# Scan levels 0 to 5 of a gated recurrence: two products of 64 stationary columns, on two halves of the partitions, in place of one of 128

## The chip, the core and the metric

The kernel runs on one core of a Trainium2 chip. The metric is the device time in microseconds (us) of one execution. A TensorE product (`mm(out, stationary, moving)`) first loads its stationary operand, up to 128 columns on 128 partitions, into the array (a load, PEld in the profile), and then streams the moving operand through it (a multiplication, PE in the profile). The result has one partition for each stationary column and one column for each moving column, and goes to a bank of PSUM. The scan's operands are plain fp32. For these the trace holds two loads and two multiplications per product, so 336 level products are 672 records of either kind.

## What is computed

Two layers run over 256 context and 256 latent tokens. Each has a gated linear recurrence with four heads, scanned in both directions. In the reference's words, for chunks of the sequence:

```python
scores = jnp.einsum('bhtk,bhsk,bhtsk->bhts', qb, kb, jnp.exp(rel))      # rel: -inf where s > t
o = (jnp.einsum('bhts,bhsv->bhtv', scores, vb)
     + jnp.einsum('bhtk,bhkv->bhtv', qb * jnp.exp(b), state))
```

After it come a pooling group, an output projection, a SwiGLU in layer 0 and a top-2-of-8 expert SwiGLU in layer 1.

## The kernel before

A tile is one head on one chunk of 128 tokens. Layer 0 has 16 tiles and layer 1 has 8 (only its latent tokens give scores). The score matrix of a tile (`amat`, 128 keys on the partitions by 128 queries) is put together in levels. `ks` and `qp` hold keys and queries of all tiles, features on the partitions. At level L, with m = 2^L, queries in one half of each block of 2m tokens meet the keys in the other half of the same block. `seg(qp, ti, 1, m, qh)` takes the 64 queries that matter. Line 1561 multiplies all 128 keys of the tile with these 64 queries, into 64 columns of a bank; eight tiles fill a bank. VectorE then copies, under a mask from `level_masks`, only the scores of matching blocks into `amat` (line 1055, `copy_predicated`). For levels 0 to 5 a block of 2m tokens lies wholly in keys 0 to 63 or wholly in keys 64 to 127, so the masked copy reads only the two diagonal quarters of the product. At level 6 (m = 64) only one half of the keys counts, and all 64 queries.

Between two levels VectorE multiplies `ks`, `qp` and the running gate products by the decays of the level (three instructions in `scan` of the VectorE program, all recorded at the helper's line 845), and signals `scan_ready`; it works on further things (`fill`): the low parts of weights (`los`, line 836), the modulation vectors of later steps (`ada`, line 916), gates (line 955). On TensorE each level waits for `scan_ready` and, from level 2 on, for the masked copies of two levels earlier (`lvl_ev`); then come its products, and then `fill(L)`: as a rule one projection block of 24 multiplications of 512 moving columns (lines 1398 to 1400, three for each of 8 steps, operands split into a high and a low part in fp32r). The order on every engine is written out by hand. There are four scans (two layers, two directions), each of seven levels, so 28 level blocks: 14 of 16 tiles and 14 of 8. Products of plain fp32 with other shapes are at lines 1549 (the diagonal, ahead of level 0), 1571 to 1592 (keys and states), 1640 and 1646 (pooling). The start of the kernel has narrow products too: line 1500 has 2 stationary columns, and lines 1509 and 1515 have operands on 2 partitions and on 1. The program builds these with a narrowed form of the array: line 1500 with a form of 128 rows by 32 columns, lines 1509 and 1515 with 32 rows by 128 columns; all others use 128 by 128.

Of the kernel before, what the change touches and what calls it, by code (L numbers as in the profile page):

```python
# [129 lines left out]
def bass_hybrid_trunk(nc, xt, cb_in, vecs, ada_p, ada_t, ws, wp_rows, rw_rows, ms, cf32, masks, out):  # L130
# [8 lines left out]
    with st:  # L139
# [48 lines left out]
        def ar(at, n):  # L188
            return arena[:, at:at + n]
# [4 lines left out]
        qp, ks, amat = ar(a_qp, 2048), ar(a_ks, 2048), ar(a_a, 2048)  # L194
# [92 lines left out]
        SB = [B[0], B[1], B[6], B[7]]  # L287
# [96 lines left out]
        def seg(ap, lo_tile, n_tiles, m, half):  # L384

            return ap[:, lo_tile * 128:(lo_tile + n_tiles) * 128].rearrange(
                "p (s b m) -> p s b m", b=2, m=m)[:, :, half, :]
# [1001 lines left out]
        def _(pe):  # L1389
            nxt = [0]  # L1390
            mm = nc.tensor.matmul
# [4 lines left out]
            def mm3(out, lh, ll, rh, rl, start, stop):  # L1396

                mm(out, lh, rh, start=start, stop=False)  # L1398
                mm(out, lh, rl, start=False, stop=False)  # L1399
                return mm(out, ll, rh, start=False, stop=stop)  # L1400
# [71 lines left out]
            def mixer(l):  # L1472
# [22 lines left out]
                else:  # L1495
# [18 lines left out]
                    for i in range(4):  # L1514
                        mm((B[3], B[4], B[5], B[7])[i][:], ones[0:1, :], c_row[:, 512 * i:512 * (i + 1)],
                           start=True, stop=True).then_inc(c_mm, 1)
# [10 lines left out]
                    for kt in range(KT):  # L1527
# [3 lines left out]
                        for b in range(2 * HEADS):  # L1531
                            bank = B[2 + b] if b < HEADS else SB[b - HEADS]
                            ins = mm3(bank[:], wh[:, b], wl[:, b], u_hi[:, kt, :], u_lo[:, kt, :], kt == 0, kt == KT - 1)
# [7 lines left out]
                def scan(d, fill):  # L1541
                    qh, kh = (1, 0) if d == 0 else (0, 1)
                    pe.wait_ge(scan_ready[l][d], 1)
                    if d == 1:
                        pe.wait_ge(o_ev[l][0], len(outs_ch[l]))
                    for g in range(nt // 4):
                        for t in range(4):
                            ti = TL[4 * g + t]
                            ins = mm(SB[g][:, t * 128:(t + 1) * 128], ks[:, ti * 128:(ti + 1) * 128],  # L1549
                                     q_t[:, ti * 128:(ti + 1) * 128], start=True, stop=True)  # L1550
                        ins.then_inc(diag_mm[l][d], 1)
                    pe.wait_ge(diag_ev[l][d], nt // 4)
                    for L in range(LEVELS):
                        m = 1 << L
                        pe.wait_ge(scan_ready[l][d], L + 1)
                        if L >= 2:
                            pe.wait_ge(lvl_ev[l][d], (L - 1) * (nt // 8))
                        for g in range(nt // 8):
                            for t in range(8):
                                ti = TL[8 * g + t]  # L1560
                                ins = mm(SB[2 * (L % 2) + g][:, t * 64:(t + 1) * 64], ks[:, ti * 128:(ti + 1) * 128],  # L1561
                                         seg(qp, ti, 1, m, qh), start=True, stop=True)
                            ins.then_inc(lvl_mm[l][d], 1)
                        fill(L)

                    pe.wait_ge(scan_ready[l][d], LEVELS + 1)
                    pe.wait_ge(lvl_ev[l][d], LEVELS * (nt // 8))
                    for g in range(3):
                        for hh in range(HEADS):
                            ti = order[d][g] * HEADS + hh  # L1570
                            ins = nc.tensor.transpose(SB[g][:, hh * 128:(hh + 1) * 128], ks[:, ti * 128:(ti + 1) * 128], ident)
                        ins.then_inc(kst_tr, 1)
                    fill("keys")
                    for g in range(3):
                        c = order[d][g]
                        pe.wait_ge(kst_ev, 3 * (2 * l + d) + g + 1)
                        for hh in range(HEADS):
                            ti = c * HEADS + hh
                            ins = mm(SB[(3, 0, 1)[g]][:, hh * 128:(hh + 1) * 128], ks[:, ti * 128:(ti + 1) * 128],
                                     v_t[:, c, hh * 128:(hh + 1) * 128], start=True, stop=True)  # L1580
                        ins.then_inc(st_mm, 1)
                    fill("states")
                    pe.wait_ge(st_ev, 3 * (2 * l + d) + 3)
                    for c in outs_ch[l]:
                        pos = order[d].index(c)
                        for hh in range(HEADS):
                            ti = c * HEADS + hh
                            o = SB[c][:, hh * 128:(hh + 1) * 128]
                            ins = mm(o, v_t[:, c, hh * 128:(hh + 1) * 128], amat[:, ti * 128:(ti + 1) * 128],  # L1589
                                     start=True, stop=(pos == 0))  # L1590
                            if pos:
                                ins = mm(o, s_t[:, pos - 1, hh, :], qp[:, ti * 128:(ti + 1) * 128], start=False, stop=True)
                        ins.then_inc(o_mm[l][d], 1)
# [50 lines left out]
                def pool_block(g):  # L1644
                    pe.wait_ge(diff_ev, 4 * l + g + 1)
                    mm(B[2 + g][:, c0:], wp[:, g, :], diff[:, g, c0:], start=True, stop=True).then_inc(pool_mm, 1)

                scan(0, fill0)
                token_major(l, outs_ch[l], 2)
                scan(1, fill1)  # L1650
                pe.wait_ge(o_ev[l][1], len(outs_ch[l]))
                for hh in range(HEADS):
                    pe.wait_ge(osq, HEADS * l + hh + 1)
                    for c in outs_ch[l]:
                        ins = mm(B[6][:, NCH * hh + c:NCH * hh + c + 1], sq_o[:, hh, c * 128:(c + 1) * 128], ones_hd[:, 0:1],
                                 start=True, stop=True)
                    ins.then_inc(oms, 1)
                pe.wait_ge(pool_lo, 4 * l + 4)
                for hh in range(HEADS):
                    pe.wait_ge(odg, l + 1)  # L1660
                    for c in outs_ch[l]:
                        ins = mm(B[2 + hh][:, c * 128:(c + 1) * 128],  # L1662
                                 stat[:, NCH * hh + c:NCH * hh + c + 1].broadcast_to((128, 128)), ident, start=True, stop=True)
# [26 lines left out]
            for f in range(22 - LAST_F):  # L1690
# [3 lines left out]
                for d in range(KT):  # L1694
                    dd = slice(d * 128, (d + 1) * 128)
                    ins = mm3(B[d][:], wh[:, dd], wl[:, dd], u_hi[:, f % KT, :], u_lo[:, f % KT, :], f == 0, False)
# [4 lines left out]
            for d in range(KT):  # L1701
                dd = slice(d * 128, (d + 1) * 128)
                for f, j in zip(range(22 - LAST_F, 22), js):
                    wh, wl = wsub(j)
                    ins = mm3(B[d][:], wh[:, dd], wl[:, dd], u_hi[:, f % KT, :], u_lo[:, f % KT, :], False, f == 21)
# [10 lines left out]
            for kt in range(KT):  # L1716
                pe.wait_ge(uh_ready, KT * FFN[1] + kt + 1)
                for c in range(2):

                    ins = mm(B[0][:, 8 * c:8 * c + 8], v32[:, kt, c * 128:(c + 1) * 128], rt[:, kt * 8:kt * 8 + 8],  # L1720
                             start=(kt == 0 and c == 0), stop=(kt == KT - 1), skip_group_check=True)
# [62 lines left out]
            with pe.Fori(0, npass) as ps:  # L1784
                with pe.Fori(0, NE) as e:
# [12 lines left out]
                    for n, (kind, c, b) in enumerate(MOE_ORDER):  # L1798
                        if b == 0 and kind == "g" and c == 2:
                            pe.wait_ge(p_ready, it + 2)  # L1800
                            for cc in range(2):
                                ins = mm(B[5][:, 0:1], pbuf[:, cc, :], tok_id[:, cc:cc + 1], start=(cc == 0), stop=(cc == 1))
# [5 lines left out]
                        if b == 0 and kind == "g" and c == 1:  # L1808
# [3 lines left out]
                            for cc in range(2):  # L1812
                                ins = mm(B[6][:, 256:258], pbuf[:, cc, :], r_cols[:, bass.ds(2 * e + 16 * cc, 2)],
                                         start=(cc == 0), stop=(cc == 1))
# [9 lines left out]
                        for half in range(2):  # L1824
                            pe.wait_ge(lo_done, it * MOE_S + (S_M + s + 1))
                            wh, wl = wsub(S_M + s)
                            if kind == "d":
# [7 lines left out]
                                for nb in range(2):  # L1835
                                    ins = mm(B[6 + nb][:], ll, wh[:, nb * 512:(nb + 1) * 512], start=False, stop=final)  # L1836
                            else:
                                bank = B[2 * (c % 2) + (kind == "u")]
                                for kk in range(2):
                                    kt = 4 * b + 2 * half + kk  # L1840
                                    ins = mm3(bank[:], xg_hi[:, kt, :], xg_lo[:, kt, :], wh[:, kk * 512:(kk + 1) * 512],
                                              wl[:, kk * 512:(kk + 1) * 512], kt == 0, kt == KT - 1)
# [137 lines left out]
```

## Time and profile before

| | |
|---|---|
| time, median of 3 runs | 1916.68 us (1910.8 to 1917.14) |
| the profiled execution, its time | 1914.84 us |
| its span, first to last instruction | 1913.0 us |
| mean granted TensorE clock | 0.977 of full speed |
| PE busy | 1849.6 us (97%) |
| weight loads busy | 1547.9 us (81%) |
| VectorE busy | 1538.8 us (80%) |
| ScalarE busy | 1069.6 us (56%) |

The busy time of PE counts the time in which at least one multiplication is recorded. Multiplications are pipelined, so each record is longer than the distance to the next one; that distance (here: the stride) is what a product costs. The four scans lie at about 81 to 251 us and 751 to 867 us of the span. The expert part begins at about 940 us.

### The profile page before, as it was taken

What the parts mean: (1) busy time and instruction counts of PE and PEld (TensorE: products, weight loads), DVE (VectorE), ACT (ScalarE), POOL (GpSimd) and SP (SyncE); (2) the same over time, 40 slices, a digit from 0 to 9 for tenths busy, and PEclk for the clock granted to TensorE, in tenths of its full rate; (3) what the DMA queues carried; (4) which work ended last, traced back from release to release, by engine and by line L of the source; (5) the groups of instructions that cost most, each with busy time, mean ns of one, the idle gap of its engine ahead of it and who ended that gap; (6) DMA issues with size and microseconds to landing.
All of it is one profiled execution on the core that took longest, in us unless ns stands there. A gap on an engine that the chain in (4) does not pass through costs nothing.

```text
span 1913.0 us, 25739 instructions
## 1 busy us (share of the span) xinstructions
PE 1849.6 (97%) x9010; PEld 1547.9 (81%) x9010; DVE 1538.8 (80%) x1833; ACT 1069.6 (56%) x1256; POOL 95.6 (5%) x133
## 2 busy tenths in 40 slices
PE   9999988999999989997999999999999999999997
PEld 4888876888887878897888888888888888888876
DVE  6885869867777655566699999999999999999997
ACT  5412133322223233233588888888888888888875
POOL 0000002000000010001000000000000000000010
PEclk9999988999999999998799999999999999999998
DMA  7522243455554313226499999999999999999993
GB/s 299 190 79 87 83 165 110 143 201 185 197 198 171 137 66 110 89 72 243 169 387 370 383 372 379 384 367 385 371 372 388 369 383 373 379 384 367 391 403 139
DMA packets 76243, 494.53 MB, mean 259 GB/s; under 512 B 8593, under 2 KB 8849, under 8 KB 22673
## 3 DMA queue, kind: packets, MB, share of 16 engines
q1 hardware_dynamic: 61346, 438.60, 59.7%
q0 software_dynamic: 14832, 55.06, 7.9%
q8 instruction: 41, 0.67, 0.1%
q14 instruction: 24, 0.20, 0.0%
HBM read 485.76 MB, written 7.86 MB: 258 GB/s over the span
## 4 chain that ended last, share of the span: by engine, by line
PE 90%; DVE 5%; DMA 1%; issue 1%; ACT 1%; POOL 1%; SPq 0%; DVEq 0%; ACTq 0%; POOLq 0%
PE bank L1398 21%; PE bank L1400 21%; PE bank L1399 21%; PE bank L1836 5%; PE bank L1833 5%; PE bank L1834 5%; PE bank L1561 4%; PE bank L1793 1%; DMA raw<-in_ws 1%; DVE w_lo L836 1%; DVE spill L916 1%; DVE arena L845 1%; PE bank L1589 1%; PE bank L1549 1%; PE bank L1662 1%
## 5 line engine op out<-in xcount | busy, mean ns | idle before, releaser
L845 DVE TENSOR_TENSOR w_lo<-raw,w_hi 128x1024 fp32r<-128x1024 f32 x452 | 546.0, 1231 | 54.0 <-ACT w_hi L547 35.8
L547 ACT ACTIVATE w_hi<-raw 128x1024 fp32r<-128x1024 f32 x452 | 472.1, 1062 | 96.1 <-PE bank L1400 78.0
L1398 PE MATMUL bank<-w_hi,u_hi 128*128 128x512 f32 x1008 | 401.2, 398 | 3.7 <-DVE w_lo L845 1.7
L1400 PE MATMUL bank<-w_hi,u_lo 128*128 128x512 f32 x1008 | 393.7, 391 | 0.0
L1399 PE MATMUL bank<-w_lo,u_hi 128*128 128x512 f32 x1008 | 393.1, 390 | 0.0
L1398 PE MATMUL bank<-u_hi,w_hi 128*128 128x512 f32 (+1 forms) x912 | 346.5, 380 | 12.9 <-DVE u_lo L886 6.5
L1399 PE MATMUL bank<-u_lo,w_hi 128*128 128x512 f32 (+1 forms) x912 | 343.6, 377 | 0.0
L1400 PE MATMUL bank<-u_hi,w_lo 128*128 128x512 f32 (+1 forms) x912 | 343.4, 377 | 0.0
L845 DVE TENSOR_TENSOR w_lo<-arena,w_hi 128x1024 fp32r<-128x1024 f32 x224 | 272.6, 1224 | 15.2 <-ACT w_hi L547 3.4
L547 ACT ACTIVATE w_hi<-arena 128x1024 fp32r<-128x1024 f32 x224 | 238.0, 1062 | 58.1 <-PE bank L1836 54.5
L534 ACT ACTIVATE w_hi<-raw 128x1024 fp32r<-128x1024 f32 x130 | 136.3, 1056 | 202.8 <-PE bank L1400 183.6
L836 DVE TENSOR_TENSOR w_lo<-raw,w_hi 128x1024 fp32r<-128x1024 f32 x130 | 158.2, 1222 | 97.1 <-ACT w_hi L534 97.0
L1398 PEld LDWEIGHTS bank<-w_hi,u_hi 128*128 128x128 f32 x1008 | 190.0, 189 | 41.5 <-DVE w_lo L845 2.4
L1400 PEld LDWEIGHTS bank<-w_hi,u_lo 128*128 128x128 f32 x1008 | 189.7, 188 | 40.7
L1399 PEld LDWEIGHTS bank<-w_lo,u_hi 128*128 128x128 f32 x1008 | 190.2, 189 | 36.7
L1398 PEld LDWEIGHTS bank<-u_hi,w_hi 128*128 128x128 f32 x912 | 173.4, 190 | 45.9 <-issue 12.4
L1400 PEld LDWEIGHTS bank<-u_hi,w_lo 128*128 128x128 f32 x912 | 173.1, 190 | 31.6
L1399 PEld LDWEIGHTS bank<-u_lo,w_hi 128*128 128x128 f32 x912 | 173.4, 190 | 30.2
L1833 PE MATMUL bank<-w_hi,u_hi 128*128 128x512 f32 x448 | 175.8, 392 | 0.0
L1834 PE MATMUL bank<-w_lo,u_hi 128*128 128x512 f32 x448 | 174.4, 389 | 0.0
L1836 PE MATMUL bank<-w_hi,u_lo 128*128 128x512 f32 x448 | 138.1, 389 | 0.0
L845 DVE TENSOR_TENSOR arena<-arena 128x1024 f32<-128x1024 f32 (+7 forms) x106 | 85.3, 851 | 62.6 <-PE bank L1561 55.6
(190 smaller groups left out, 1696.7 us busy)
## 6 DMA issues: line engine op xcount, KB each, us to landing
raw<-in_ms SPq DMA_DIRECT2D x226, 1024.0 KB, 7.3
arena<-in_ms SPq DMA_DIRECT2D x112, 1024.0 KB, 7.3
raw<-in_ws SPq DMA_DIRECT2D x68, 1024.0 KB, 4.8
raw<-in_ada_t POOLq DMA_DIRECT2D x71, 512.0 KB, 3.7
arena<-in_ada_t POOLq DMA_DIRECT2D x9, 512.0 KB, 6.8
arena<-in_ada_p SPq DMA_DIRECT2D x4, 1024.0 KB, 11.8
arena<-in_ada_t SPq DMA_DIRECT2D x3, 1024.0 KB, 20.6
h<-in_xt SPq DMA_DIRECT2D x2, 1024.0 KB, 7.8
```

The costliest lines, as they stand in the source:

```text
L534: nc.scalar.activation(shaped(w_hi[:, j % NS, :], strided), half_of(raw[:, u % NR, :], half, strided), ACT.Copy).then_inc(hi_done, 1)
L547: nc.scalar.activation(w_hi[:, (S0["moe"] + s) % NS, :], half_of(m_slot(n % NRM), s % 2, 0), ACT.Copy).then_inc(hi_done, 1)
L836: nc.vector.tensor_tensor(shaped(w_lo[:, j % NS, :], strided), half_of(raw[:, u % NR, :], half, strided), shaped(w_hi[:, j % NS, :], strid ...
L845: return nc.vector.tensor_tensor(out, a, b, op)
L916: ins = nc.vector.tensor_tensor_reduce(spent, ada_buf(n), c_b[:, s_, :], 1.0, vec[:, b0:b0 + 1], ALU.mult, ALU.add, mod[:, l, blk, s_:s_ + 1])
L1398: mm(out, lh, rh, start=start, stop=False)
L1399: mm(out, lh, rl, start=False, stop=False)
L1400: return mm(out, ll, rh, start=False, stop=stop)
L1561: ins = mm(SB[2 * (L % 2) + g][:, t * 64:(t + 1) * 64], ks[:, ti * 128:(ti + 1) * 128], seg(qp, ti, 1, m, qh), start=True, stop=True)
L1833: mm(B[6 + nb][:], lh, wh[:, cc], start=first, stop=False)
L1834: mm(B[6 + nb][:], lh, wl[:, cc], start=False, stop=False)
L1836: ins = mm(B[6 + nb][:], ll, wh[:, nb * 512:(nb + 1) * 512], start=False, stop=final)
```

## The change

In `scan` of the TensorE program, the one product of line 1561 becomes two for levels 0 to 5: keys 0 to 63 with the first 32 of the 64 queries into partitions 0 to 63 of the bank, and keys 64 to 127 with the other 32 queries into partitions 64 to 127. At level 6 it becomes one product of the 64 keys that count (`kh` says which half) with all 64 queries. Nothing else is changed; the off-diagonal quarters of the bank keep old content, which no masked copy takes.

```diff
-                                ins = mm(SB[2 * (L % 2) + g][:, t * 64:(t + 1) * 64], ks[:, ti * 128:(ti + 1) * 128],
-                                         seg(qp, ti, 1, m, qh), start=True, stop=True)
+                                qs = seg(qp, ti, 1, m, qh)
+                                bk = SB[2 * (L % 2) + g]
+                                if m == 64:
+                                    ins = mm(bk[64 * kh:64 * kh + 64, t * 64:(t + 1) * 64],
+                                             ks[:, ti * 128 + 64 * kh:ti * 128 + 64 * kh + 64], qs, start=True, stop=True)
+                                else:
+                                    half = 32 // m
+                                    for x in range(2):
+                                        ins = mm(bk[64 * x:64 * x + 64, t * 64 + 32 * x:t * 64 + 32 * x + 32],
+                                                 ks[:, ti * 128 + 64 * x:ti * 128 + 64 * x + 64],
+                                                 qs[:, half * x:half * (x + 1), :], start=True, stop=True)
```

The built program gives the new products a form of the array of 128 rows by 64 columns: 312 of them at the lower column position (0) and 312 at the upper (64). All around them keep the form of 128 by 128. So each of the 28 level blocks begins and ends with a change of form.

TensorE's rows at the end of the scan of layer 0 in the second direction (levels 5 and 6, with the pooling products of line 1640 between), before:

```order
L1400 MATMUL bank3<-u_hi,w_lo 128x512
L1561 MATMUL bank6<-arena 128x64 x8
L1561 MATMUL bank7<-arena 128x64 x8
L1640 MATMUL bank2<-raw,arena 128x256 x4
L1640 MATMUL bank3<-raw,arena 128x256 x4
L1561 MATMUL bank0<-arena 128x64 x8
L1561 MATMUL bank1<-arena 128x64 x8
L1640 MATMUL bank4<-raw,arena 128x256 x4
```

The same place after the change (line 1640 is line 1649 there):

```order
L1400 MATMUL bank3<-u_hi,w_lo 128x512
L1569 MATMUL bank6<-arena 64x32 x16
L1569 MATMUL bank7<-arena 64x32 x16
L1649 MATMUL bank2<-raw,arena 128x256 x4
L1649 MATMUL bank3<-raw,arena 128x256 x4
L1564 MATMUL bank0<-arena 64x64 x8
L1564 MATMUL bank1<-arena 64x64 x8
L1649 MATMUL bank4<-raw,arena 128x256 x4
```

Nothing moved; a level below 6 has twice as many products of a quarter of the size, and level 6 has as many of half the size. VectorE's rows are the same in both.

## Rows read from the trace of the kernel before

**Rows 1.** The page: busy time by engine, then the last chain by engine.
```profile
PE 1849.6 (97%) x9010; PEld 1547.9 (81%) x9010; DVE 1538.8 (80%) x1833; ACT 1069.6 (56%) x1256; POOL 95.6 (5%) x133
...
PE 90%; DVE 5%; DMA 1%; issue 1%; ACT 1%; POOL 1%; SPq 0%; DVEq 0%; ACTq 0%; POOLq 0%
```
**Rows 2.** The last chain at 90 to 112 us: start us, us, what.
```profile
98.31 3.52 PE bank L1561 x32
101.83 0.29 PE bank L1398
102.12 0.23 PE bank L1399
...
107.36 3.52 PE bank L1561 x32
```
**Rows 3.** Groups of one line: durations ns min/median/max, first and last start, forms.
```profile
L1561 PEld LDWEIGHTS bank<-arena x672: 186/192/334, 85.8 to 853.1; 128*128 128x128 f32 x168
L1561 PE MATMUL bank<-arena x672: 217/275/416, 85.8 to 853.2; 128*128 128x64 f32 x168
...
L1500 PEld LDWEIGHTS bank<-arena,c_col x32: 80/85/129, 10.1 to 28.5; 128*2 128x2 f32 x32
L1500 PE MATMUL bank<-arena,c_col x32: 591/592/1061, 10.1 to 28.9; 128*2 128x512 f32 x32
...
L1406 PE MATMUL bank<-ones_d,arena x64: 243/250/373, 18.5 to 1905.0; 128*128 128x1 f32 x64
...
L1549 PE MATMUL bank<-arena x96: 271/275/377, 81.2 to 822.7; 128*128 128x128 f32 x96
```
**Rows 4.** Timeline, PE and its loads, where level 1 begins: start us, us, engine, line.
```profile
97.92 0.39 PE L1400 MATMUL bank<-w_hi,u_lo 128*128 128x512 f32 x1
97.93 0.64 PEld L1561 LDWEIGHTS bank<-arena 128*128 128x128 f32 x4
...
98.15 0.44 PE L1561 MATMUL bank<-arena 128*128 128x64 f32 x3
```
**Rows 5.** Timeline, PE and its loads, where level 1 ends.
```profile
101.22 0.61 PE L1561 MATMUL bank<-arena 128*128 128x64 f32 x4
101.64 0.48 PE L1398 MATMUL bank<-w_hi,u_hi 128*128 128x512 f32 x1
...
101.28 0.42 PEld L1561 LDWEIGHTS bank<-arena 128*128 128x128 f32 x3
```
**Rows 6.** Timeline, PE: a piece of the diagonal products, with 128 moving columns.
```profile
81.52 1.28 PE L1549 MATMUL bank<-arena 128*128 128x128 f32 x10
```
**Rows 7.** Timeline, PE and its loads, at changes of the array's form near the start.
```profile
17.59 1.02 PE L1500 MATMUL bank<-arena,c_col 128*2 128x512 f32 x2
18.54 0.38 PE L1406 MATMUL bank<-ones_d,arena 128*128 128x1 f32 x2
...
19.90 0.58 PE L1406 MATMUL bank<-ones_d,arena 128*128 128x1 f32 x4
...
19.99 0.41 PEld L1406 LDWEIGHTS bank<-ones_d,arena 128*128 128x128 f32 x3
20.42 0.40 PEld L1509 LDWEIGHTS bank<-cst,arena 2*128 2x128 f32 x3
...
22.06 0.30 PEld L1419 LDWEIGHTS bank<-cst,stat 128*128 128x128 f32 x2
22.48 0.09 PEld L1500 LDWEIGHTS bank<-arena,c_col 128*2 128x2 f32 x2
```
**Rows 8.** Timeline of VectorE, layer 0: its multiplications of each level, and its wait before.
```profile
110.91 2.70 DVE L845 TENSOR_TENSOR arena<-arena 128x1024 f32<-128x1024 f32 x3 [0.18 <-PE bank L1561]
...
119.96 2.56 DVE L845 TENSOR_TENSOR arena<-arena 128x1024 f32<-128x1024 f32 x3 [1.58 <-PE bank L1561]
...
199.19 2.99 DVE L845 TENSOR_TENSOR arena<-arena 128x1024 f32<-128x1024 f32 x3
```
**Rows 9.** Who waited for whom, 90 to 150 us: us in total, times, longest.
```profile
DVE arena L845 <- PE bank L1561: 12.8, 7, 5.0
```
**Rows 10.** Stretches: us, PE busy (instructions), granted clock, DMA share, GB/s.
```profile
85.81:90.46 4.65, 4.65 (x32) 0.76 0.14 53
90.46:98.15 7.69, 7.69 (x26) 0.70 0.00 0
98.15:101.64 3.49, 3.49 (x33) 1.00 0.40 150
101.64:107.20 5.56, 5.56 (x27) 1.00 0.04 7
22.50:29.50 7.00, 7.00 (x17) 1.00 1.00 418
```

## The prediction, made before the changed kernel ran

> **What bounds the kernel now.** I read the page's busy shares and chain first: PE is busy 97% of the span and the last chain is 90% PE [rows 1]. So what a stretch of TensorE costs is what the kernel pays, unless TensorE waits there. Then the chain around one level [rows 2]: 32 records of line 1561 (3.52 us) with fill on both sides and nothing between. In 90 to 150 us, layer 0's first direction, VectorE waits for the products at all seven levels, 12.8 us in sum [rows 9]. The products are on the path.
>
> Next, what one product costs. Four multiplications in a row last 0.61 us and one lasts 0.275, so the stride is (0.61 - 0.275)/3 = 0.112 us; the loads give (0.42 - 0.192)/2 = 0.114 [rows 3, 5]. Is that the moving operand or the load? With 128 moving columns ten records take 1.28 us at 0.275 each, a stride of 0.112 again [rows 3, 6], and with a single moving column four take 0.58 at 0.25 each, 0.110 [rows 3, 7]. One, 64 or 128 moving columns cost the same. So the stride is that of **loading 128 columns** of the stationary operand, and the moving operand is free. Two records make a product: 0.224 us. One stream of 512 moving plain-fp32 columns has a stride of 1.02 - 0.592 = 0.428 us [rows 3, 7], 0.84 ns a column, so 64 moving columns occupy 0.053 us and 32 occupy 0.027.
>
> **The change, part by part.** The halving of the moving side (64 to 32 columns) brings nothing by itself. The stationary side decides: 128 columns once before, 64 columns twice now.
>
> *Load of 64 columns.* A load record of 128 columns lasts 192 ns, one of 2 columns 85 [rows 3]: 107 ns for 126 columns, 0.85 ns each. The stride of 112 is 107 of these plus 5 fixed. For 64 columns I take half of the 107, plus 5: 0.058 us. If a narrow load is rounded up to the 32 columns of its form, the slope is 107/96, and 64 columns cost 0.112 - 0.071 = 0.041. The other end is that a narrow load saves nothing, 0.112; the 85 ns of line 1500 speak against it. I take 0.058, since proportion is the plainest reading of the two rows. It stays above the 0.027 of the moving side. So with loads one after another a product pair of 64 columns costs 4 x 0.058 = 0.232 us against 0.224: **nothing won on levels 0 to 5**. The array swallows the same number of columns, in more pieces.
>
> *Strides within blocks.* Levels 0 to 5 have 12 blocks of 16 tiles and 12 of 8. A block of 16 tiles goes from 31 strides of 0.112 to 63 of 0.058, +0.18 us; one of 8 from 15 to 31, +0.12. Sum 12 x 0.18 + 12 x 0.12 = +3.6 us. Level 6 has as many products as before with half the columns: 31 x (0.058 - 0.112) = -1.67 us, twice, and 15 x (-0.054) = -0.81, twice. Sum -5.0 us.
>
> *Changes of form.* The new products use the array in a form of 64 columns, their neighbours in one of 128. The trace of before has such changes near the start [rows 7]. The last multiplication of line 1500 starts at 17.59 + 0.43 = 18.02 and streams 0.43, until 18.45; the next load, of the full form, starts at 18.54, 0.09 later, though everything before shows a load starting with the preceding multiplication. From line 1406 to 1509 loads are at 19.99 + 2 x 0.11 = 20.21 and 20.42, a distance of 0.205 instead of 0.112: again 0.09. From 1419 to 1500: 22.17 to 22.48 is 0.31, that is 0.112, then 0.107 of moving columns, then 0.09. So a change of form costs a pause of 0.09 us, and the load behind it is no longer hidden. Where form stays, as at the start of level 1, the load starts at 97.93, with the multiplication of 97.92 [rows 4]. The Trainium skill, "TensorEngine Tiling (Array Packing)", section "Tiling Modes", says that changing the mode, and not just the tile, drains TensorE; the trace agrees, at 0.09 us.
>
> Priced per block. Entry: before, first product 0.227 after the last fill multiplication began (97.92 to 98.15). Now 0.213 of streaming, 0.09 of pause, 0.058 of load: 0.36, so +0.135. Exit: before, one stride of 0.112 until the fill's load is in. Now 0.027 + 0.09 + 0.112 = 0.23, so +0.12. Four level-0 blocks follow a wait, where the load lay open anyway: -0.054 in place of +0.135. Sum 24 x 0.135 - 4 x 0.054 + 28 x 0.12 = **+6.4 us**. Its bounds: 0, if this form change costs nothing, and +13 if pauses are twice as long, which no row shows.
>
> *The rest.* 1152 more records on TensorE (576 loads, 576 multiplications) are issued behind one another; the shortest step from a load to its multiplication is 0.03 us (20.21 to 20.24, the last of the four from 19.90 [rows 7]), below 0.058. VectorE's instructions are the same, and read whole banks as before: 0. Its share in the cover: after the products it needs 2.6 to 3.0 us until the next level is free, under a fill of 5.56 us [rows 8, 10], so a later product moves both together and nothing new waits.
>
> **Sum:** 3.6 - 5.0 + 6.4 = +5 us. The profiled execution took 1914.84 us, so 1919.8; that execution lies 1.8 us below the median. I predict **1920**.
>
> **Rivals.**
>
> *The two halves load side by side* (faster). Nothing in the rows has two column positions in use, so they don't exclude it. If the upper half's load may start as soon as the lower half's second multiplication is issued, 0.03 us after its load, a product's four loads start at 0, 0.058, 0.088, 0.146, and the next tile's at 0.176. That is 0.056 less per product, 288 products: -16 us, so 1904. If they overlap fully, a product costs 0.116: 0.116 x 288 = -33 us on the sum. VectorE would give some back, about 2 us: at some levels it has only 0.18 us of slack, or none [rows 8]. That ends at 1889. The Trainium skill, "TensorEngine Tiling (Array Packing)", section "Tiling Modes", says that tiles work independently and that loads and multiplications of different tiles can run in parallel. By that page it is this rival. I give 0.24 to the staggered form and 0.10 to the full one, since it takes both halves' loads in the stationary path at once, which no row shows.
>
> *Going from one half to the other costs a pause like a change of form* (slower). Then each half of a product has its first load open: 0.058 + 0.058 + 0.027 + 0.09 = 0.233, 0.466 a product in place of 0.232, +67 us over 288: 1987. It decides early: with 576 such steps, 8 ns each make the kernel 0.5% slower. For it: the pause is in the rows for every narrowing seen. Against: in these rows the form changes, and here only the position does. 0.12.
>
> *No load under a multiplication in narrowed form.* A record would cost 0.058 + 0.027 = 0.085: +31 us on levels 0 to 5, +3 on level 6, so 1954. The rows speak against it: line 1500 has the narrowed form, and its strides of 0.428 leave its loads of 0.085 no place but under the multiplications [rows 3, 7]. 0.04. The Trainium skill, "TensorE: Matmul & The Clock Gate", section "The mechanism", says that a load overlaps running multiplications only when the row group differs; here it is the same in all rows, and they overlap.
>
> *The clock falls more often* (slower). The first level block, behind a wait, ran at a mean clock of 0.76 and the fill behind it at 0.70, in part at 1.2 GHz: 4.65 and 7.69 us against 3.49 and 5.56 at full clock [rows 10], 3.3 us lost. The new blocks contain two pauses and smaller products. If four more of the 14 large ones fell so, +13 us: 1933. Against: line 1500, with 2 of 128 columns in use, kept full clock for 7 us [rows 10], so idle columns alone don't do it. 0.12.
>
> That the change doesn't do what it says is excluded: the built program has 624 products in the form of 64 columns.
>
> **How the numbers follow.** My forecast (loads one after another) has 0.38. The sum of +5 us is 0.26%; a measurement of this kernel tells about 0.5% from no change, so I count within 9.6 us as same. Faster: the staggered form mostly (0.17 of 0.24), the full one (0.10), and 0.03 of the forecast with pauses cheaper than taken or loads at 0.041: 0.30. Slower: 0.12 + 0.04 + 0.09 of the clock, and 0.02 of the forecast: 0.27. The rest, 0.43, is same. The range takes in both forms of parallel loads and the fallen clock, 1888 to 1938; left out are the two dear rivals, 0.16.
>
> **What would show it.** The distance between loads inside a level block: 0.058 by the forecast; 0.03 and 0.058 in turn, with an average of 0.044, if the halves overlap; alternating with a hole of 0.09 if the step between halves costs. A level block of 16 tiles below 6 should take 3.49 + 0.4 = 3.9 us from first product to first fill; at level 6 about 2.1. The last load of a block and the first of the fill should be about 0.12 + 0.06 apart, and each entry should show 0.30 from the last fill multiplication to the load. The prediction falls if the load of 64 columns isn't half that of 128, or if VectorE, rather than TensorE, ends the wait at levels of layer 0.

## The result, and the profile after

| | before | changed |
|---|---|---|
| time, median | 1915.24 us (4 runs) | 1886.98 us (4 runs, 1885.81 to 1887.64) |
| ratio, 95% interval | | 0.9854 [0.9841, 0.9866] |
| span of the profiled execution | 1913.0 us | 1885.7 us |
| mean granted TensorE clock | 0.977 | 0.978 |
| PE busy | 1849.6 us | 1821.4 us |

The kernel became 28 us faster. I had forecast 5 us slower, with a range down to 1888: the sign was wrong, and the time lies just outside the range. No median in this document counts the one slow execution, of the kernel before, which took 3761.91 us.

The page of the changed kernel, busy time and chain, to read beside [rows 1]:

```profile
PE 1821.4 (97%) x9586; PEld 1511.7 (80%) x9586; DVE 1537.6 (82%) x1833; ACT 1070.0 (57%) x1256; POOL 95.7 (5%) x133
...
PE 88%; DVE 8%; issue 1%; ACT 1%; POOL 1%; DMA 1%; DVEq 0%; ACTq 0%; SPq 0%; POOLq 0%
```

TensorE has 576 more multiplications and is busy 28.2 us less, and its loads are busy 36.2 us less. VectorE and ScalarE are busy as long as before, within 1.2 us. VectorE's share in the last chain went from 5% to 8%, which will matter below.

The groups of the new lines, 1569 for levels 0 to 5 and 1564 for level 6 (durations ns min/median/max, first and last start, forms), to read beside [rows 3]:

```profile
L1569 PEld LDWEIGHTS bank<-arena x1152: 132/138/138, 88.4 to 825.2; 128*64 128x64 f32 x192
L1569 PE MATMUL bank<-arena x1152: 222/223/244, 88.4 to 825.3; 128*64 128x32 f32 x192
...
L1564 PEld LDWEIGHTS bank<-arena x96: 132/138/138, 134.5 to 828.4; 128*64 128x64 f32 x96
L1564 PE MATMUL bank<-arena x96: 222/222/270, 134.5 to 828.5; 128*64 128x64 f32 x96
```

A load of 64 columns lasts 138 ns, 54 less than one of 128. The price of a narrow load was estimated rightly. Now the timeline of PE and its loads at the start of level 1, to read beside [rows 4], then at the end of it, beside [rows 5], then at the start of level 6:

```profile
95.72 0.39 PE L1400 MATMUL bank<-w_hi,u_lo 128*128 128x512 f32 x1
96.04 0.48 PE L1569 MATMUL bank<-arena 128*64 128x32 f32 x9
...
96.04 0.37 PEld L1569 LDWEIGHTS bank<-arena 128*64 128x64 f32 x10 [0.35 <-issue]
...
97.61 0.38 PEld L1569 LDWEIGHTS bank<-arena 128*64 128x64 f32 x10
98.03 0.19 PEld L1398 LDWEIGHTS bank<-w_hi,u_hi 128*128 128x128 f32 x1
98.14 0.19 PEld L1399 LDWEIGHTS bank<-w_lo,u_hi 128*128 128x128 f32 x1
...
134.55 0.48 PEld L1564 LDWEIGHTS bank<-arena 128*64 128x64 f32 x7 [0.35 <-issue]
```

At level 6 only one column position is in use. Seven loads last 0.48 us, and (0.48 - 0.138)/6 = 0.057 us a load: my forecast for all levels. At level 1, with both positions in use, ten loads last 0.37 us, and (0.37 - 0.138)/0.058 = 4: ten loads in the time of four strides and a load, that is five pairs. **Two loads run at a time.** A product costs 0.117 us instead of 0.224. A block of level 6 costs about as much as one of the levels below (2.01 us from 134.55 to the next fill, against 1.99): half the loads, but one at a time.

How much this is over a level, by the timeline of PE (each row is the whole block of a level; the distance between the starts of two is the period of a level). Changed kernel, layer 0, then layer 1:

```profile
96.04 2.06 PE L1569 MATMUL bank<-arena 128*64 128x32 f32 x64
103.69 2.06 PE L1569 MATMUL bank<-arena 128*64 128x32 f32 x64
...
742.90 1.12 PE L1569 MATMUL bank<-arena 128*64 128x32 f32 x32
749.62 1.13 PE L1569 MATMUL bank<-arena 128*64 128x32 f32 x32
```

and the kernel before, layer 1 (its layer 0 is in [rows 2]):

```profile
760.96 1.89 PE L1561 MATMUL bank<-arena 128*128 128x64 f32 x16
768.22 1.89 PE L1561 MATMUL bank<-arena 128*128 128x64 f32 x16
```

In these rows the period falls in layer 0 from 107.36 - 98.31 = 9.05 to 7.65 us, in layer 1 from 7.26 to 6.72. If all 28 blocks gained that, it would be 14 x 1.40 + 14 x 0.54 = 27.2 us, and the span fell by 27.3. That the two agree is partly chance, as the stretches show. Before (stretch, us, PE busy with its instructions, granted clock, DMA share, GB/s; the second row is the stretch between the two scans of layer 0, the others are the four scans):

```profile
85.81:146.87 61.06, 61.06 (x368) 0.94 0.24 86
146.87:186.15 39.28, 36.15 (x223) 1.00 0.21 74
186.15:242.03 55.88, 55.88 (x361) 1.00 0.20 71
753.61:799.58 45.97, 45.55 (x256) 1.00 0.19 65
823.79:853.29 29.50, 29.00 (x228) 1.00 0.21 77
```

and after:

```profile
88.39:136.56 48.17, 48.00 (x561) 1.00 0.26 86
136.56:178.72 42.16, 37.59 (x222) 0.96 0.27 97
178.72:224.88 46.16, 45.99 (x552) 1.00 0.26 87
736.19:778.74 42.55, 41.45 (x352) 1.00 0.20 65
802.96:828.60 25.64, 24.80 (x324) 1.00 0.24 89
```

The four scans became 29.9 us shorter. 3.3 us of this is the low clock in the first level block of before and the fill behind it [rows 10], which the changed kernel's profile doesn't have at that place; 26.6 us is left for the level blocks. Between the scans of layer 0, where the program is the same, the changed kernel takes 2.9 us more; the experiments with VectorE relieved come back to this. The rest of the span differs by 0.3 us in sum, with 2.6 us more ahead of the first scan and 2.6 us less behind the last one.

The granted clock moves the time of the kernel before by itself: among its executions on record, those of 1908 to 1909 us had a mean clock of 0.981 to 0.983, and those of 1917 us one of 0.976 or 0.977. The 28 us lie between the medians; below the fastest execution of the kernel before, the changed kernel's median lies by 21 us.

### The profile page after: what moved, and what is told of

It is laid out like the page before. It is cut to its first block, busy times and chain, and to the rows that moved or that the text cites. A ratio compares the mean times of both kernels' runs of the same rounds, so it can differ in the third digit from the quotient of the medians.

```text
span 1885.7 us, 26891 instructions
## 1 busy us (share of the span) xinstructions
PE 1821.4 (97%) x9586; PEld 1511.7 (80%) x9586; DVE 1537.6 (82%) x1833; ACT 1070.0 (57%) x1256; POOL 95.7 (5%) x133
## 4 chain that ended last, share of the span: by engine, by line
PE 88%; DVE 8%; issue 1%; ACT 1%; POOL 1%; DMA 1%; DVEq 0%; ACTq 0%; SPq 0%; POOLq 0%
PE bank L1398 21%; PE bank L1400 21%; PE bank L1399 21%; PE bank L1845 5%; PE bank L1842 5%; PE bank L1843 5%; DVE arena L845 2%; DVE w_lo L836 1%; PE bank L1802 1%; DVE spill L916 1%; PE bank L1569 1%; PE bank L1500 1%; DVE arena L1055 1%; PE bank L1598 1%; PE bank L1549 1%
## 5 line engine op out<-in xcount | busy, mean ns | idle before, releaser
L534 ACT ACTIVATE w_hi<-raw 128x1024 fp32r<-128x1024 f32 x130 | 136.3, 1055 | 196.2 <-PE bank L1400 156.5
L1398 PEld LDWEIGHTS bank<-u_hi,w_hi 128*128 128x128 f32 x912 | 173.2, 190 | 47.5 <-issue 12.4
```

The source lines that it names most:

```text
L534: nc.scalar.activation(shaped(w_hi[:, j % NS, :], strided), half_of(raw[:, u % NR, :], half, strided), ACT.Copy).then_inc(hi_done, 1)
```

## The experiments

All times are medians, and each ratio is to the kernel before, which ran beside each of three groups of runs. It gave 1916.29 us beside one position, halves grouped by eight, alternate forms and four positions; 1914.01 us beside the three kernels with VectorE relieved and the diagonal in halves; and 1915.06 us beside level 6 alone, halves grouped by two and quarters with the diagonal.

**Both halves at one column position.** This leaves the scores of the upper keys out.

```diff
-ins = mm(bk[64 * x:64 * x + 64, t * 64 + 32 * x:t * 64 + 32 * x + 32],
+ins = mm(bk[0:64, t * 64 + 32 * x:t * 64 + 32 * x + 32],
```

> The changed kernel, but both halves of a level product go to the lower column position (partitions 0 to 63 of the bank), so the scores of the upper keys are missing from the output. Same number and size of products. Theory A (the gain of the change comes from loads at two column positions running at once): all loads now stand in one position and follow one another at 0.058 us, a product costs 0.232 us instead of 0.117, +0.115 x 288 = +33 us: 1920 us. Theory B (narrow products are cheap by themselves, by their smaller moving side or a cheaper narrow load): no change, 1887 us.

1916.72 us, ratio 1.0018 [1.0000, 1.0035]. The whole gain is gone. The chain of waits of this kernel shows one level block:

```profile
101.61 3.85 PE bank L1569 x64
```

3.85 us for 16 tiles against 3.49 before [rows 10] and 1.99 (96.04 to 98.03) in the changed kernel. Number, size and shape of the products are those of the changed kernel; only the column position of the upper half differs. So the gain comes from the two positions, and neither from the smaller moving side nor from the cheaper load by itself. (The column position of a product and the half of the partitions that it writes are one choice; no run separates them.) This run is also what I had forecast for the change itself: a block of 3.9 us, and a time 5 us above the kernel before (the interval measured is 0 to 6.7 us above it).

**The order of the halves.** First, in each bank, eight lower halves and then eight upper ones; second, two and two. The diffs show the order alone; levels 0 to 5 have their own loop in both.

```diff
-for t in range(8):
-    for x in range(2):
+for x in range(2):
+    for t in range(8):
```

> The changed kernel with another order: in each bank first the eight lower halves, then the eight upper halves. Same products, same result. Theory A with loads started strictly in order: loads of one position stand behind one another, nothing runs side by side but at the one step in the middle, +33 us: 1920 us. Theory A with a queue that pulls the other position's loads forward over waiting ones: between 1887 and 1920, near 1887 if it reaches 16 loads and multiplications ahead. Theory B: 1887 us.

1909.36 us, ratio 0.9965 [0.9950, 0.9981].

```diff
-for t in range(8):
-    for x in range(2):
+for x, t in [(x, 2 * p + r) for p in range(4) for x in range(2) for r in range(2)]:
```

> The changed kernel with the halves of two tiles grouped: lower, lower, upper, upper. In the version grouped by eight, each switch of halves saved 0.21 us against one position alone, as if TensorE could look some 4 loads past the one that waits. If that reach is the rule, groups of 4 loads (two products) are almost fully covered: within 4 us of the changed kernel, 1887 to 1891. If only directly neighbouring loads of different positions overlap, half the pairs are lost: about 1903.

1889.7 us, ratio 0.9870 [0.9842, 0.9898]. One level block, from the timelines of the two kernels on PE (the eights, then the twos), each with the first fill multiplication behind it:

```profile
95.22 3.30 PE L1571 MATMUL bank<-arena 128*64 128x32 f32 x64
98.45 0.50 PE L1398 MATMUL bank<-w_hi,u_hi 128*128 128x512 f32 x1
```

```profile
96.25 2.08 PE L1570 MATMUL bank<-arena 128*64 128x32 f32 x64
98.25 0.50 PE L1398 MATMUL bank<-w_hi,u_hi 128*128 128x512 f32 x1
```

Grouped by eight a block takes 3.23 us, by two 2.00, alternating 1.99, at one position 3.85. The block by eights has three steps from one half to the other, and saves (3.85 - 3.23)/3 = 0.21 us at each, some 3.5 strides of 0.058. The loads ahead of the first of these steps and at it, in the kernel by eights (stretch, us, loads busy and how many of them run in it, granted clock, DMA share, GB/s):

```profile
95.22:95.94 0.72, 0.72 (x13) 1.00 0.00 0
95.94:96.12 0.18, 0.18 (x9) 1.00 0.00 0
```

Of the 16 loads of the first eight lower halves, 13 have started in the first 0.72 us, some 0.058 apart. In the next 0.18 us nine are running: two of those 13, and seven new ones, where one position alone would start three. So the upper half's loads begin while three lower ones still wait, and both positions load at once until the lower ones are through: TensorE starts the other position's loads over three waiting ones. Four loads of one half in a row are hidden almost wholly; sixteen are not. The order in which the program alternates is part of the gain.

**How dear a change of form is.** Every second tile of levels 0 to 5 in the old way.

```diff
+elif t % 2:
+    ins = mm(bk[:, t * 64:(t + 1) * 64], ks[:, ti * 128:(ti + 1) * 128], qs, start=True, stop=True)
 else:
     half = 32 // m
```

> The changed kernel with every second tile of levels 0 to 5 multiplied the old way (one product of 128 stationary columns), so that the form of the array changes twice per two tiles. If each change of form costs a pause of 0.1 us and an open load: two tiles take 0.117 + 0.027 + 0.1 + 0.224 + 0.053 + 0.1 = 0.62 us, a block of 16 tiles 4.97 instead of 1.87, +3.1 us x 12 and +1.55 x 12: +56 us, 1943 us. If the pause is only seen behind long multiplications and short ones have none: two tiles take about 0.42, +1.5 x 12 + 0.75 x 12 = +27 us, 1914 us.

1944.57 us, ratio 1.0136 [1.0114, 1.0159]. The timeline of PE in a level block:

```profile
101.62 0.31 PE L1571 MATMUL bank<-arena 128*64 128x32 f32 x4
101.86 0.43 PE L1567 MATMUL bank<-arena 128*128 128x64 f32 x2
102.22 0.31 PE L1571 MATMUL bank<-arena 128*64 128x32 f32 x4
```

Two tiles take 102.22 - 101.62 = 0.60 us, where 0.62 was worked out with a pause of 0.1 at each change. The pause holds behind short multiplications too. Half of the tiles keep the cheap product, and yet the kernel is 28 us slower than before. But not all of this is the price of the changes of form. At full clock a large block takes 4.71 us (101.62 to 106.33) and a small one 2.29, against 1.99 and 1.05 in the changed kernel: 12 x 2.72 + 12 x 1.24 = 47.5 us, which gives 1934.5 and not 1943. The rest is the clock. The levels 1 to 5 of layer 0's second direction in this kernel (us, PE busy, granted clock, DMA share, GB/s):

```profile
206.57:265.33 58.76, 58.76 (x338) 0.76 0.20 68
```

There the clock was at its lower level, 0.50, in four stretches of 6.8 us and the start of a fifth, though TensorE never stopped. The level blocks of the first direction kept full clock in the same kernel; why these didn't is open. That 1944.57 meets 1943 is luck in part.

**Level 6 alone.**

```diff
 if m == 64:
     (as in the change)
 else:
-    half = 32 // m
-    for x in range(2):
-        ...
+    ins = mm(bk[:, t * 64:(t + 1) * 64], ks[:, ti * 128:(ti + 1) * 128], qs, start=True, stop=True)
```

> Only level 6 is changed (one product of 64 stationary columns per tile), levels 0 to 5 as before. The trace of the changed kernel shows 0.058 us a record there, where only one column position is used, so 1.36 us less per large block and about 0.54 per small one, two of each: -3.8 us against the kernel before, 1911.5 us. It is the part of the gain that needs no two positions; my own prediction had -5.0 + 1.0 for it.

1912.01 us, ratio 0.9990 [0.9976, 1.0004]. The median lies 3 us below, in line with 3.8, but the interval reaches 1; this run alone doesn't prove the share of level 6. The changed kernel is 25 us below this one, so levels 0 to 5 brought most of the 28 us.

**Four positions.** Levels 0 to 4 in four products of 32 columns, since their blocks of up to 32 tokens lie within a quarter.

```diff
+elif m <= 16:
+    n4 = 16 // m
+    for y in range(4):
+        ins = mm(bk[32 * y:32 * y + 32, t * 64 + 16 * y:t * 64 + 16 * y + 16],
+                 ks[:, ti * 128 + 32 * y:ti * 128 + 32 * y + 32],
+                 qs[:, n4 * y:n4 * (y + 1), :], start=True, stop=True)
 else:
     half = 32 // m
```

> Levels 0 to 4 in four products of 32 stationary and 16 moving columns per tile, at four column positions; level 5 in halves and level 6 in one half as in the changed kernel. Same result. Theory A carried on (four positions load at once): a load of 32 columns is 0.032 us, a product 0.064 instead of 0.117, 240 products: -12.8 us, less 2 or so that VectorE gives back: 1876 us. If the issue binds (loads in the changed kernel start 0.006 us apart, 16 records per tile): 0.10 per tile, -3 us: 1884 us. If only two positions run at once: 4 x 0.032 = 0.128 per tile, +3 us: 1890 us.

1885.57 us, ratio 0.9831 [0.9813, 0.9849]: within the noise of the changed kernel. But not because the loads don't overlap. The timeline of the loads in one level block:

```profile
96.35 1.20 PEld L1569 LDWEIGHTS bank<-arena 128*32 128x32 f32 x128 [0.35 <-issue]
97.58 0.19 PEld L1398 LDWEIGHTS bank<-w_hi,u_hi 128*128 128x128 f32 x1
```

128 loads in 1.20 us. The eight loads of a tile cost about 0.07 us, near the 0.064 estimated for four at a time, and a large block takes 1.23 us against 1.99, a small one 0.67 against 1.05 or 1.06. Over ten large and ten small blocks this is 11.5 us on TensorE, and 10 of them didn't reach the time. Who waited for whom at 90 to 150 us gives one of the places:

```profile
PE bank L1586 <- DVE arena L1055: 5.1, 1, 5.1
```

At the end of layer 0's first scan TensorE waits 5.1 us for VectorE's last masked copies (line 1055) before the transposes, 1.3 more than in the changed kernel. In the whole kernel its waits for VectorE ahead of level products rose from 3.7 to 5.9 us, and those for ScalarE (line 677) ahead of a fill from 1.4 to 2.7. Behind the 5.1 us of waiting the granted clock was 0.50 for 6.8 us, where the changed kernel has 3.4 us of it, which costs some 1.7 us more. Together these are some 6.5 us; the rest isn't traced.

**VectorE relieved.** The masked copies cut to one tile of eight, which leaves most scores out, in the kernel before, in the changed one and in the one with quarters. The edit, the same in all three:

```diff
-av = A3[:, t0 + 8 * g:t0 + 8 * g + 8, :].rearrange(...)
-mv = msk[:, d, L, :].unsqueeze(1).broadcast_to((128, 8, 64)).rearrange(...)
-dv = bk[:].rearrange("p (t s m) -> p t s m", t=8, m=m)
+av = A3[:, t0 + 8 * g:t0 + 8 * g + 1, :].rearrange(...)
+mv = msk[:, d, L, :].unsqueeze(1).broadcast_to((128, 1, 64)).rearrange(...)
+dv = bk[:, 0:64].rearrange("p (t s m) -> p t s m", t=1, m=m)
```

> The kernel before with VectorE's masked copies of each level cut to one tile of eight (line 1055), so most scores are missing from the result; about 2 us less VectorE work in a large level block. It gives the base without VectorE as a second bound. TensorE hardly waits for VectorE in the scans of the kernel before (3.4 us ahead of the transposes, 3.6 us at the level products, part of it latency), so 2 to 5 us faster: about 1912 us, by every theory.

> The changed kernel with the same cut of VectorE's masked copies. If VectorE takes back part of the gain of the change (its wait ahead of the transposes grew from 3.4 to 5.0 us), this pair differs by more than 28 us, by 1.5 to 4 us more: about 1881 us. If VectorE takes nothing back, the difference stays at 28 us: 1884 us.

> The version with four products of 32 stationary columns for levels 0 to 4, with the same cut of VectorE's masked copies. A large block of it takes 1.23 us on TensorE against 1.99 in the changed kernel, a small one 0.67 against 1.06, together 11.5 us; only 1.4 us of it reached the time. If VectorE is what took the rest back, this one is 8 to 11 us faster than the changed kernel with the same cut: about 1871 us. If something else (ScalarE, the weight stream, the issue of instructions) took it back, it is within 2 us of that kernel.

1912.27 us, ratio 0.9995 [0.9981, 1.0009]; 1881.68 us, 0.9837 [0.9811, 0.9863]; and 1872.93 us, 0.9790 [0.9764, 0.9815]. With VectorE relieved the quarters bring 8.8 us, without it 1.4. So 7.4 us of what was missing is VectorE's copies and what hangs on them; the other 2.7 of the 11.5 us are missing in the relieved pair too, where TensorE's waits for line 677 rose from 1.4 to 3.7 us. VectorE is the second bound: after the change it stands close behind TensorE in layer 0. In the changed kernel at 90 to 150 us it waits for the level products once, 2.2 us, instead of seven times [rows 9], and the last chain at 90 to 112 us, which was all TensorE before, runs through it (DVE):

```profile
by line: DVE arena L845 34.9%; DVE arena L1055 20.0%; DVE w_lo L836 15.5%; DVE spill L916 10.9%; issue 8.3%; DVE arena L916 5.5%; DVE raw L916 3.7%; PE bank L1569 2.2%; DVE mod L916 0.5%
```

The same wait as above, in the changed kernel (its longest wait of PE at 90 to 150 us) and in the changed kernel relieved:

```profile
PE bank L1580 <- DVE arena L1055: 3.8, 1, 3.8
```

```profile
PE bank L1580 <- DVE arena L1055: 1.2, 1, 1.2
```

Before the change it was 2.4 us, so the wait grew by 1.4. The clock adds to it. Behind the 3.8 us in which TensorE did nothing, the changed kernel has this stretch (us, PE busy, granted clock, DMA share, GB/s):

```profile
145.70:149.10 3.40, 3.02 (x14) 0.50 0.74 193
```

The kernel before has a clock of 1.00 at that place. The longer wait and this low clock make up about the 2.9 us by which the changed kernel is longer between the scans of layer 0 (39.28 and 42.16 us); in the two relieved kernels the same stretch takes 38.30 and 38.18 us, with no difference. So VectorE already takes back some 3 us of the gain in the profiled executions. By the times of the light pair (1912.27 - 1881.68 = 30.6 against 28.3) it is about 2, which the intervals don't separate from nothing.

**Further versions.** The diagonal products (line 1549) in halves, and then quarters both there and at levels 0 to 4.

```diff
-ins = mm(SB[g][:, t * 128:(t + 1) * 128], ks[:, ti * 128:(ti + 1) * 128],
-         q_t[:, ti * 128:(ti + 1) * 128], start=True, stop=True)
+for x in range(2):
+    o = slice(ti * 128 + 64 * x, ti * 128 + 64 * x + 64)
+    ins = mm(SB[g][64 * x:64 * x + 64, t * 128 + 64 * x:t * 128 + 64 * x + 64], ks[:, o],
+             q_t[:, o], start=True, stop=True)
```

> The changed kernel with the diagonal products of line 1549 split in the same way: two of 64 stationary and 64 moving columns per tile, of which VectorE takes the diagonal alone. Same result. A bank of four tiles then takes 0.47 us instead of 0.90 on TensorE, but VectorE's multiplication of each bank takes 0.69 and follows bank by bank. The stretch from the first diagonal product to level 0 shrinks from 4.6 to about 3.7 us in layer 0 and from 2.7 to about 2.2 in layer 1: -2.5 us, 1884.5 us, if the halves run side by side here too; no change if they don't.

1883.30 us, ratio 0.9849 [0.9821, 0.9876]. The timeline where this scan starts:

```profile
83.97 1.95 PEld L1551 LDWEIGHTS bank<-arena 128*64 128x64 f32 x64 [0.55 <-DVE arena L845]
83.97 2.08 PE L1551 MATMUL bank<-arena 128*64 128x64 f32 x64
84.97 2.48 DVE L845 TENSOR_TENSOR arena<-bank,cst 128x512 f32<-128x512 f32 x4
...
87.50 0.31 PE L1571 MATMUL bank<-arena 128*64 128x32 f32 x4 [1.45 <-DVE arena L845]
```

64 loads and 64 multiplications of 64 moving columns in 2 us, 0.058 for two of each. One such stream occupies 0.053 by the estimate from line 1500 [rows 3, 7], so here **the multiplications too run side by side**; one after another they would need 64 x 0.053 = 3.4 us. From the first diagonal product to level 0 it is now 3.5 us instead of 4.6; VectorE's part is what is left. The median is 3.7 us below the changed kernel's, but the intervals of the two ratios overlap.

> Both further steps together: levels 0 to 4 and the diagonal in four products of 32 stationary columns per tile. Same result. The quarters brought 1.4 us and the diagonal in halves 3.7; VectorE binds in layer 0, so quarters of the diagonal add nothing to halves (VectorE's 0.69 per bank is the bound there). Together 4 to 5 us below the changed kernel: 1882 us. If VectorE is bound all through and only its start counts, 1880.

1879.04 us, ratio 0.9825 [0.9802, 0.9848], the fastest of all with a whole result. Its median is 8 us below that of the changed kernel; the intervals of the two ratios overlap a little, so the step from one to the other is likely and not shown.

## Why the prediction was wrong, point by point

- **What bounds the kernel:** right. TensorE's stride was the path, and it was set by the load: [rows 3 to 6] and the kernel with one position agree. Of the 26.6 us that the level blocks became shorter, all but some 3 us reached the time. After the change it is no longer TensorE alone: in layer 0's first scan the last chain runs through VectorE. That comes near one of the signs that I had named for being wrong, though TensorE doesn't wait at the levels there but ahead of the transposes.
- **Load of 64 columns, 0.058 us:** right, 0.057 at level 6. **Strides within blocks, +3.6 us:** about right for one position, where a large block up to the next fill took 3.85 us against 3.49, 0.36 more, and 0.18 + 0.12 = 0.30 was forecast; it assumes that the loads follow one another, which is the next point.
- **"So with loads one after another a product pair of 64 columns costs 4 x 0.058 = 0.232 us":** this is the step that failed. The number is right for one position, as the run with both halves there shows (a block of 3.85 us). At two positions the loads run in pairs: 0.117 us a product, 288 products, -33 us. I had the mechanism as a rival, "if they overlap fully", and gave it 0.10, with the argument that no row showed two loads in the stationary path at once. But no row could: the kernel before never used two positions. Missing rows spoke neither for nor against, and I read them as against. The Trainium skill, "TensorEngine Tiling (Array Packing)", section "Tiling Modes", says that tiles work independently and can load and multiply in parallel; the trace agrees, with ten loads in 0.37 us. The rival deserved more than the 0.34 I gave both forms.
- **The staggered form of that rival:** wrong too. It assumed that a position's multiplication must be issued before the other's load. In the trace ten loads take the time of five pairs, and the grouping by eight shows that loads are started over waiting ones.
- **Changes of form, +6.4 us:** right, a little low. The load now starts 0.32 us after the last fill multiplication (95.72 to 96.04), where I had 0.30. From that multiplication to the next fill's first load it is 98.03 - 95.72 = 2.31 us, of which the 16 products are 1.87. With one position, levels and changes of form together cost 9.51 - 9.05 = 0.46 us a large block (the level blocks there start at 101.61 and 111.12), and the forecast was 0.18 + 0.135 + 0.12 = 0.44. The upper bound of +13 was added up wrongly: only 0.09 of each term is pause, so pauses twice as long would make it about +11.
- **Level 6, -5.0 us:** its strides were as forecast. With its changes of form the expected share is -3.8, measured -3 without certainty.
- **VectorE gives back about 2 us in the full form:** a little low, and at another place. I named the levels with little slack; it shows ahead of the transposes at the scan's end. The traces show 2.9 us there, of which 1.4 is the longer wait and the rest the lower clock behind it. The sum of the full form was 1919.8 - 33.4 = 1886.4 before this, and the measured time is 1887.0. That it comes so near is partly luck: the profiled execution from which I added up had lost 3.3 us to the clock at its first level, and the changed kernel didn't lose them there. The edge of my range, 1888, had been cut to this sum without room for noise.
- **The rival of a pause at each step between halves:** wrong, there is none; it would have shown as a hole between loads. **No load under a multiplication:** wrong, as thought; its price for level 6 should have been 5 us and not 3, since the moving side there has 64 columns. **The clock:** its mean is as before (0.978 against 0.977), and the level blocks kept full clock. The falls lie at other places: the one at the first level is gone, one behind the wait for VectorE is new, and so is one in the narrow products at the start. My argument from the 7 us of line 1500 at full clock doesn't hold: in the changed kernel, whose program is the same there, the clock fell in that stretch, of which line 1500 takes the part from 24.9 us on:

```profile
22.50:29.50 7.00, 7.00 (x22) 0.76 1.02 426
```

  And in the kernel with alternate forms the clock did fall more often, as this rival said.

## What to carry to other kernels

Where a small product of plain fp32 is bound by the load of its stationary columns, as here, cut it along masked or unused quarters into pieces at different column positions and alternate the positions piece by piece; the pieces load and multiply at once. Put such pieces together in long runs, since each entry into and exit from the narrowed form costs an open load and a pause of about 0.1 us. When a mechanism can't be seen in the trace of before because the kernel never uses it, let the range hold its full effect, and look who is second in line before taking the next step: here 10 of the 11.5 us that quarters won on TensorE didn't arrive, and relieving VectorE brought back 7.4 of them.

## What the runs showed of the hardware that I had not expected

- Loads at two column positions overlap fully (a pair per 0.058 us), and at four positions nearly so (about 0.07 us for eight loads of 32 columns, where one load of 128 took 0.112; 0.064 would be full overlap, by my estimate of 0.032 a load).
- Multiplications at two positions, with 64 moving columns each, overlap as well: 64 in 2 us at the diagonal.
- TensorE looks past waiting loads of one position to those of another: three waiting loads far in the kernel grouped by eight (blocks of 1.99, 2.00, 3.23 and 3.85 us for one, two, eight tiles in a row and a single position).
- A change of the array's form costs a pause of about 0.1 us and an open load, behind long and short multiplications alike.
